# One loop over all experts, with the next expert's down blocks staged and moved by GpSimd

**Trace summary.** One profiled execution on the slowest core, in us unless ns is written; L12 is line 12 of the kernel. 1 busy time (PEld: TensorE's weight loads), 2 busy tenths in 40 slices (PEclk: granted clock), 3 DMA queues, 4 the chain that ended last, 5 costly groups with the idle time before them and its releaser, 6 DMA issues.

```text
span 1281.6 us, 21966 instructions
## 1 busy us (share of the span) xinstructions
PE 1108.4 (86%) x7288; PEld 463.7 (36%) x7289; DVE 416.6 (33%) x1295; ACT 194.3 (15%) x427; POOL 44.0 (3%) x27
## 2 busy tenths in 40 slices
PE   4999998976858888679979998999999979869986
PEld 0667664643223223223323332333333323223332
DVE  2133635434215222223233224233223323322233
ACT  2323242122101000011101111011111101101100
POOL 0141110002000000000000000000000000000000
PEclk8998997986979989999999999999999999988988
DMA  9963218730979999999999999999999999999992
GB/s 379 344 232 119 91 68 326 280 131 26 395 313 423 422 422 422 422 422 422 421 422 422 421 423 422 421 422 422 422 422 421 422 422 422 422 422 422 421 421 104
DMA packets 76889, 454.99 MB, mean 355 GB/s; under 512 B 9868, under 2 KB 14732, under 8 KB 24524
## 3 DMA queue, kind: packets, MB, share of 16 engines
q1 hardware_dynamic: 70304, 449.76, 85.6%
q10 hardware_dynamic: 6540, 4.60, 1.3%
HBM read 451.17 MB, written 3.17 MB: 355 GB/s over the span
## 4 chain that ended last, share of the span: by engine, by line
PE 58%; DMA 26%; issue 5%; SPq 5%; DVE 4%; ACT 2%; DVEq 0%; POOL 0%; ACTq 0%
DMA ring<-w_gu 20%; PE psum L907 12%; PE psum L941 11%; PE psum L593 6%; PE psum L900 4%; SPq L507 4%; DMA ring<-w_down 4%; PE psum L978 3%; PE psum L862 3%; PE psum L802 3%; PE psum L897 2%; PE psum L602 2%; DMA ring<-w_ada 2%; PE psum L557 2%; PE psum L870 1%
## 5 line engine op out<-in xcount | busy, mean ns | idle before, releaser
L907 PE MATMUL psum<-ring,work 128*32 128x512 f32 (+1 forms) x1792 | 328.8, 632 | 46.2 <-DMA ring<-w_gu 39.1
L941 PE MATMUL psum<-ring,work 128*32 128x256 f32 (+1 forms) x1760 | 205.8, 470 | 22.5 <-issue 11.2
L1699 DVE SCALAR_TENSOR_TENSOR x<-psum,tiny,x 128x256 f32<-128x256 f32 (+1 forms) x512 | 155.2, 376 | 203.0 <-PE psum L978 203.0
L907 PEld LDWEIGHTS psum<-ring,work 128*32 128x32 f32 (+1 forms) x1792 | 84.1, 126 | 247.1 <-issue 141.1
L1668 DVE TENSOR_SCALAR work<-csb 96x128 bf16<-96x128 f32 x64 | 15.4, 280 | 406.3 <-PE psum L907 337.5
L1050 ACT ACTIVATE work<-psum 128x256 f32<-128x256 f32 (+5 forms) x215 | 88.2, 430 | 336.8 <-PE psum L941 210.7
L941 PEld LDWEIGHTS psum<-ring,work 128*32 128x32 f32 (+1 forms) x1760 | 78.3, 123 | 134.6 <-issue 100.1
L1305 ACT ACTIVATE work<-work 128x128 f32<-128x128 f32 (+2 forms) x64 | 24.2, 378 | 574.3 <-DVE work L1683 574.3
L593 PE MATMUL psum<-h,ring 128*128 128x320 f32 x320 | 91.9, 445 | 1.2 <-ACT h L1085 1.2
L978 PE MATMUL psum<-work 32*128 32x320 f32 (+1 forms) x576 | 79.6, 478 | 4.7 <-issue 3.3
L593 PEld LDWEIGHTS psum<-h,ring 128*128 128x128 f32 x320 | 62.3, 196 | 27.4 <-issue 3.7
(11 more groups left out here) (213 smaller groups left out, 704.8 us busy)
## 6 DMA issues: line engine op xcount, KB each, us to landing
ring<-w_gu SPq DMA_DIRECT2D x256, 1024.0 KB, 25.7
ring<-w_down SPq DMA_DIRECT2D x128, 1024.0 KB, 23.4
ring<-w_ada SPq DMA_DIRECT2D x12, 2048.0 KB, 9.0
ring<-w_in SPq DMA_DIRECT2D x7, 2048.0 KB, 30.4
ring<-w_out SPq DMA_DIRECT2D x2, 2048.0 KB, 11.1
x<-xT SPq DMA_DIRECT2D x1, 1280.0 KB, 6.0
yT<-x SPq DMA_DIRECT2D x2, 640.0 KB, 4.1
work<-b_exp ACTq DMA_DIRECT2D x3, 384.0 KB, 16.5
```

The costliest lines, as they stand in the source:

```text
L907: last = mm(o, xg[:, kk, 0:m], cols(ring[:, kk, :]), start=False, stop=kk == KD - 1)
L941: last = mm(o, actT[:, kk, cols], ring[:, GU_UNITS + kk // 2, c1_:c1_ + n], start=False, stop=kk == 7)
L1699: last = stt(x[:, f, cols], bank[SPREAD_BANKS[u]][:, cols], mod[:, 40 + f, sq_:sq_ + 1], x[:, f, cols], ALU.mult, ALU.add)
```

**Old kernel.**

| | us |
|---|---|
| median of 3 runs (1273.98 to 1276.8) | 1274.47 |
| the profiled execution's own time | 1283.42 |
| its span | 1281.6 |
| TensorE (PE) busy | 1108.4 |
| VectorE (DVE) busy | 416.6 |
| ScalarE (ACT) busy | 194.3 |
| GpSimd (POOL) busy | 44.0 |

**Reference program.**

```python
def moe_ffn(h, w_router, b_router, w_gu, b_gu, w_down, b_down):   # 32 experts, top 4
    logits = h @ w_router + b_router
    top_val, top_idx = lax.top_k(logits, 4)
    gates = softmax(top_val)
    # for each expert e, with its tokens tok and their gates:
    xb = h[tok]
    gu = xb @ w_gu[e] + b_gu[e]                  # w_gu[e]: 1024 x 2048, float32
    x_glu, x_lin = split(gu)                     # both clamped at 7
    act = x_glu * sigmoid(1.702 * x_glu) * (x_lin + 1)
    out = (act @ w_down[e] + b_down[e]) * gate   # w_down[e]: 1024 x 1024, float32
    acc[tok] += out
x = x + ga2 * acc
```

**Patch.** All 32 experts run in one loop on TensorE, ScalarE and VectorE. For expert 0 the scatter of "the expert before" works on zeroed buffers and a count of 0; for expert 31 the gather of "the expert after" works on a count of 0 and ranks of -1. On TensorE the loop's head is put at the start of a block of instructions, and one load brings three counts to registers. A stage of 4 blocks is taken from the work area; SyncE fetches the down blocks of experts 1 to 31 to it, and GpSimd copies each to its place in the ring when the block there has been used. The stage is filled for expert 1 once the attention part is through with that memory. Some buffers move to make room.

```diff
+STAGE = DN_UNITS * UNIT
+        stage = work[:, 0:STAGE].rearrange("p (j n) -> p j n", j=DN_UNITS)
+        take4, at4 = region(STAGE)
...
         def passes(eng, start, expert, finish):
             eng.wait_ge(cnt_ready, 1)
             start(0, 0, 0)
-            expert(0, 0, 0, True, False)
             most = eng.value_load(cmaxi[0:1, 0:1], min_val=0, max_val=T)
-            with eng.Fori(1, NE - 1) as e:
+            head = {eng.engine: 0} if eng is nc.tensor else None
+            with nc.Fori(0, NE, engines=[eng.engine], head_slot=head) as e:
                 expert(e, e, 0, False, False)
-            expert(NE - 1, NE - 1, 0, False, True)
             finish(NE - 1, 0)
...
-            for j, (dst, src) in enumerate(expert_units(0)):
-                sp.wait_ge(*used_before(PRE + j // 2 - SLOTS))
-                sp.dma_start(dst, src).then_inc(unit_full[j], 16)
-            def load_expert(e, turn):
-                for j, (dst, src) in enumerate(expert_units(e)):
-                    sp.wait_ge(*used_unit(j, turn - 1))
-                    sp.dma_start(dst, src).then_inc(unit_full[j], 16)
-            with sp.Fori(1, NE) as e:
-                load_expert(e, e)
+            def load_gu(e, turn):
+                for j in range(GU_UNITS):
+                    sp.wait_ge(gu_used, (turn - 1) * GU_UNITS + (j + 1))
+                    sp.dma_start(ring[:, j, :], gu_rows[e, :, j, :]).then_inc(unit_full[j], 16)
+            def load_dn(e, turn):
+                for j in range(DN_UNITS):
+                    sp.wait_ge(unit_full[GU_UNITS + j], turn * 16)
+                    sp.dma_start(stage[:, j, :].rearrange("p (k n) -> p k n", k=2), dn_rows[e, :, j, :, :]).then_inc(stage_full[j], 16)
...
+            sp.wait_ge(state_ps, MLH)
+            sp.wait_ge(sb_stored, 16 * 3)
+            sp.wait_ge(conv_stored, 16 * 2)
+            load_dn(1, 1)
+            load_gu(1, 1)
+            load_dn(2, 2)
+            load_gu(2, 2)
+            with sp.Fori(3, NE) as e:
+                load_gu(e, e)
+                load_dn(e, e)
...
             def expert(turn, e, b, begins, ends):
-                n = count(pe, e)
-                before = None if begins else count(pe, e - 1)
-                after = None if ends else count(pe, e + 1)
-                pe.wait_ge(xg_ready, turn + 1)
-                by_size(pe, n, b, lambda groups: (up_bias(turn, groups), gate_up(0, 3, turn, groups)))
+                if begins:
+                    before, n, after = None, count(pe, e), count(pe, e + 1)
+                else:
+                    before, n, after = [pe.snap(r) for r in counts]
+                at = ahead(turn, b)
+                pe.wait_ge(xg_ready, at + 1)
+                by_size(pe, n, b, lambda groups: (up_bias(at, groups), gate_up(0, 3, turn, groups)))
+                if not ends:
+                    pe.reg_load(counts, cnti[0:1, bass.ds(e + 1, 3)])
...
+            nc.gpsimd.memset(otok[:, 0:256], 0.0).then_inc(otok_ready, 1)
+            nc.gpsimd.memset(spread, 0.0).then_inc(spread_ready, 1)
+            def bring_down(turn):
+                for j in range(DN_UNITS):
+                    g.wait_ge(stage_full[j], turn * 16)
+                    g.wait_ge(dn_used, (turn - 1) * DN_UNITS + (j + 1))
+                    nc.gpsimd.tensor_copy(ring[:, GU_UNITS + j, :], stage[:, j, :]).then_inc(unit_full[GU_UNITS + j], 16)
+            with g.Fori(1, NE) as e:
+                bring_down(e)
```

More of the change, by code:

```diff
@@ L73 @@
 for _n, _w in (("ident", P), ("ones", P), ("blk", P), ("tri", P), ("mask_s", 320), ("mask_i", 320), ("sel", MLH * P),
-               ("iota", CAP), ("stack", NE)):
+               ("iota", CAP), ("stack", NE + 1)):
     CONST[_n] = (_at, _at + _w)
@@ L116, in build @@
         tiny = sb("tiny", [P, 400])
+        rows = sb("rows", [P, 4, T])
         modrow = sb("modrow", [P, 4, P])
@@ L186, in build @@
         sq = mix
-        take4, at4 = region(0)
+        stage = work[:, 0:STAGE].rearrange("p (j n) -> p j n", j=DN_UNITS)
+        take4, at4 = region(STAGE)
         h2p = take4(3, 3, D, dt=BF16)
@@ L196, in build @@
         res = work[:, res_at:res_at + 3 * 512].rearrange("p (a n) -> p a n", a=3)
-        otok = take4(D)
         spread = take4(T)
-        spread_b = take4(T)
         lgT = spread
         pick = take4(3, CAP, dt=BF16)
-        wpick = take4(3, CAP)
-        wpick_b = take4(3, CAP)
-        xtok = h[:].rearrange("p k t -> p (k t)")[:, 0:D]
+        hflat = h[:].rearrange("p k t -> p (k t)")
+        xtok = hflat[:, 0:D]
+        otok = hflat[:, D:2 * D]
+        rflat = rows[:].rearrange("p a t -> p (a t)")
+        wpick, wpick_b = [rflat[:, i * 3 * CAP:(i + 1) * 3 * CAP].rearrange("p (t n) -> p t n", t=3) for i in range(2)]
+        spread_b = rflat[:, 6 * CAP:6 * CAP + T]
         member = take4(3, NE)
         gate = take4(3, NE)
-        rank = take4(3, NE)
+        rank = take4(3, NE + 1)
         lg = take4(3, NE)
@@ L243, in build @@
         cmaxi = tn(1, dt=I32)
-        cnti = tn(NE, dt=I32)
-        rows = sb("rows", [P, 4, T])
+        cnti = tn(NE + 3, dt=I32)
         ld_small = sem("ld_small")
@@ L255, in build @@
         unit_full = [sem(f"unit_full{i}") for i in range(UNITS)]
+        stage_full = [sem(f"stage_full{i}") for i in range(DN_UNITS)]
         v_chain, a_chain, g_chain = sem("v_chain"), sem("a_chain"), sem("g_chain")
@@ L392, in halves @@
             return slice(0, n), slice(n, 2 * n)
[L394 to L400, removed]
+        gu_rows = w_gu.rearrange("o e (k p) n -> (o e) p k n", p=P)
+        dn_rows = w_down.rearrange("o e (j p k) n -> (o e) p j k n", p=P, k=2)
         def used_before(n):
@@ L412, in used_before @@
             return xo_ps, 4 * (n - 2 * ADA) + 4
[L414 to L418, removed]
         def passes(eng, start, expert, finish):
@@ L440, in count, with ahead @@
         def count(eng, e):
-            return eng.value_load(cnti[0:1, bass.ds(e, 1)], min_val=0, max_val=T)
+            return eng.value_load(cnti[0:1, bass.ds(e + 1, 1)], min_val=0, max_val=T)
+        def ahead(turn, b):
+            return turn if isinstance(b, int) else turn + 1
         def by_size(eng, n, b, body):
@@ L498, in _ @@
                     sp.dma_start(early[:, slot], src).then_inc(slot_full[slot], 16)
-            for j, (dst, src) in enumerate(expert_units(0)):
-                sp.wait_ge(*used_before(PRE + j // 2 - SLOTS))
-                sp.dma_start(dst, src).then_inc(unit_full[j], 16)
-            def load_expert(e, turn):
-                for j, (dst, src) in enumerate(expert_units(e)):
-                    sp.wait_ge(*used_unit(j, turn - 1))
-                    sp.dma_start(dst, src).then_inc(unit_full[j], 16)
-            with sp.Fori(1, NE) as e:
-                load_expert(e, e)
+            def load_gu(e, turn):
[6 more added lines that the diff above has]
+                    sp.dma_start(stage[:, j, :].rearrange("p (k n) -> p k n", k=2), dn_rows[e, :, j, :, :]).then_inc(stage_full[j], 16)
+            for j in range(GU_UNITS):
+                sp.wait_ge(*used_before(PRE + j // 2 - SLOTS))
+                sp.dma_start(ring[:, j, :], gu_rows[0, :, j, :]).then_inc(unit_full[j], 16)
+            for j in range(DN_UNITS):
+                sp.wait_ge(*used_before(PRE + (GU_UNITS + j) // 2 - SLOTS))
+                sp.dma_start(ring[:, GU_UNITS + j, :].rearrange("p (k n) -> p k n", k=2), dn_rows[0, :, j, :, :]).then_inc(unit_full[GU_UNITS + j], 16)
+            sp.wait_ge(state_ps, MLH)
[8 more added lines that the diff above has]
+                load_dn(e, e)
             yv = yT.rearrange("(k p) t -> p k t", p=P)
@@ L515, in store_y @@
                 for half in range(2):
-                    sp.wait_ge(acc_ready, turn * 8 + 4 * half + 4)
+                    sp.wait_ge(acc_ready, turn * 8 + 4 * half + 20)
                     sp.dma_start(yv[:, half:KD:2, :], x[:, half:KD:2, :]).then_inc(y_stored, 16)
@@ L524, in _ @@
                     with sp.Fori(0, NE) as e:
-                        load_expert(e, b * NE + e)
+                        load_gu(e, b * NE + e)
+                        load_dn(e, b * NE + e)
                     store_y(b * NE + (NE - 1))
@@ L834, in _ @@
             for tt, (t0, n) in enumerate(TILES):
-                last = mm(bank[7][0:n, tt * NE:(tt + 1) * NE], lgT[:, t0:t0 + n], K("stack"), start=True, stop=True)
+                last = mm(bank[7][0:n, tt * NE:(tt + 1) * NE], lgT[:, t0:t0 + n], K("stack")[:, 0:NE], start=True, stop=True)
             last.then_inc(logit_ps, 1)
@@ L864, in gather, with turn_x @@
                 last.then_inc(gath_ps, 1)
-            def turn_x(turn, groups):
-                pe.wait_ge(xtok_ready, turn + 1)
+            def turn_x(at, groups):
+                pe.wait_ge(xtok_ready, at + 1)
                 for c in range(8 // groups):
@@ L884, in _, with up_bias @@
             PART_A, PART_B = slice(0, 64), slice(64, 96)
-            def up_bias(turn, groups):
```

(87 more changed lines are left out.)

**Effect.** Faster: a run takes 1.1% less time than it did.

The change took 1262.44 us (median of 4 runs, 1260.88 to 1265.66) where the kernel before took 1275.63 us on the same chip (1273.98 to 1278.41): a ratio of 0.9893, 95% interval 0.9869 to 0.9918, so 13.2 us faster. The forecast was 1269 us, 5 us faster.

The account below looks back on a forecast made before the run. From about 380 us the weight stream at 422 GB/s was taken to set the pace. About 4 us from the early fetch plus one us for code gave 1274.5 - 5 = 1269 us, range 1259 to 1281 us.

Parts of the forecast that it names:

- I count one more us of gain: Ahead of expert 2: expert 0's loop pass delays it, code already loaded for expert 1 pulls it forward; net gain one us.
- About 4 us for the early fetch: Expert 1's down blocks land in idle time, worth 9.9 us; a stream pause before expert 3 leaves about 4 us.
- I charge nothing: GpSimd's four copies per expert lie ahead of their use by most of an expert, so they cost 0 us.
- The rival: Copies, empty work or fetches cost TensorE 2.0 us an expert, 1.6 spare; time ends near 1282 us; slower has chance 0.22.
- about even: At the end, the last expert's fresh code goes, an empty gather and the finish's fresh code come; no net change.

**Why the direction was right and the size too small.**

The main cause of the gain is the one loop, and in it that expert 1 no longer runs through code that TensorE has yet to fetch. With the loop alone, no stage and no copies, the kernel took 1266.3 us against 1275.9 us: 9.6 of the 13.2 us. With code of their own for the first and the last expert, as before, and only the loop's head put at the start of a block of instructions, it took 1276.7 us, ratio 1.000; with the loop alone and code of its own for the last expert 1267.4 us. So what counts is that expert 0 goes through the loop. The queue that brings instructions bears this out: between 313 and 345 us, while expert 0 ran, it brought six packets in the kernel before and six in the change; between 345 and 385 us it brought six more in the kernel before, while expert 1 ran, and none in the change. For which engine they came the view does not say.

The two kernels with expert 31 kept apart differ in one more thing that could bear on the time: with expert 0 in the loop, TensorE loads its three counts one expert ahead, and some 25 us in which it waits at the head of the passes for nothing that the profile shows ("issue") are gone. No run takes that away alone. But from 385 us on the stream moves 422 GB/s either way, and the waits for weights grew from 46.0 us (36.9 + 9.1) to 79.3 us (60.6 + 10.2 + 8.5, with the loop alone), so what was freed there became waiting. Ahead of 385 us lie only the heads of experts 1 and 2, 2.0 and 1.9 us in the kernel before.

**The step that failed: "I count one more us of gain" for the code.** The loop alone measured 9.6 us. The prediction saw that TensorE reached expert 2 at 382.5 us because of its own code, and then kept that date as if the loop would hardly move it. Counted from expert 0's start it moved by some 19 us: from the first gate-up matmul of expert 0 to that of expert 2 took 69.2 us in the kernel before, 50.0 in the change, 49.8 with the loop alone. The stalls of expert 1 in before, about 16 us of issue in pieces of up to 5.16 us, fell into its first pass through the loop. The longest, in the timeline of TensorE in the kernel before (start us, us, engine, line, operation, in brackets the idle time before it), up to the head of expert 2:

```profile
356.42 1.45 PE L978 MATMUL psum<-work 64*128 64x320 f32 x8 [2.88 <-issue]
...
368.90 0.69 PE L870 MATMUL psum<-csb,h 128*128 128x128 f32 x2 [3.38 <-issue]
374.75 5.44 PE L941 MATMUL psum<-ring,work 128*32 128x256 f32 x64 [5.16 <-issue]
...
382.32 2.75 PE L907 MATMUL psum<-ring,work 128*32 128x512 f32 x24
```

What they cost is read from the weight stream. In the kernel before with only the loop's head moved to the start of a block of instructions (its profile lies at its median) the stream loses 14.6 us between 313 and 385 us, as 422 GB/s less the rate of each window gives; with the loop alone 5.3 us. Two of these windows, first with only the head moved, then with the loop alone (us, busy us by engine, granted TensorE clock, DMA share, GB/s):

```profile
343.00:355.00 12.00, 8.36 (x60) 2.62 (x60) 3.93 (x16) 0.00 (x0) 0.00 (x0) 0.72 0.66 246
...
365.00:375.00 10.00, 1.43 (x16) 0.77 (x20) 0.00 (x0) 0.02 (x1) 0.00 (x0) 0.50 0.69 283
```

```profile
343.00:355.00 12.00, 11.48 (x123) 4.68 (x119) 7.89 (x30) 3.29 (x8) 0.00 (x0) 1.00 1.01 427
...
365.00:375.00 10.00, 7.66 (x83) 2.69 (x79) 4.29 (x16) 1.91 (x7) 0.00 (x0) 0.83 1.01 422
```

From expert 0's start to the end of the stream those two need 944.1 us (1250 us + 5 us x 234/422 of the last window with weights, less 308.7) and 934.2 us (1240 + 5 x 216/422, less 308.4), and all that follows takes 22.1 and 21.6 us. In this pair 9.9 us of the gain are in the stream, which breaks off for less time, and 0.5 us at the end. The profile of the kernel before itself, of a run some 8 us above the median, splits it otherwise: 940.8 us to the end of the stream (1250 us + 5 us x 338/422, less 313.2) and 27.6 us behind it, with 3.5 us of issue in expert 31's gate-up matmuls. So that part of the gain lies in the stream is shown, 6.6 to 9.9 us; how much lies at the end stays open.

**About 4 us for the early fetch: the size held, in part by luck.** The prediction took 9.9 us for the fetch in idle time and gave some 6 back to a pause of the stream ahead of expert 3's blocks. Against the loop alone the full change is 3.9 us faster; with the stage filled only behind expert 1's gate-up blocks it is 4.3 us slower than the change and as slow as without a stage. The intervals of the three overlap (0.9869 to 0.9918 the change, 0.989 to 0.9943 the loop alone, 0.9907 to 0.9948 the later fill), so the 4 us are a middle figure. The traces, one of each kernel, show what it is made of. Counted from expert 0's start, the stream ends after 934.2 us with the loop alone, 930.7 us with the later fill (1230 us + 10 us x 363/422, less 307.9) and 926.7 us in the change (1230 us + 10 us x 394/422, less 312.6). So the room of four blocks lets the stream end 3.5 us sooner, and the fetch in idle time 4.0 us more. Behind the stream's end 2.5 and 3.0 us go back: what follows takes 24.1 us with the later fill and 24.6 us in the change, against 21.6 us. The forecast had neither the gain of the room nor this loss, and the two nearly cancel. The pause that it argued with was seen with the stage in the old code, at 159 and 176 GB/s between 365 and 385 us; in the change the stream moved 420 to 426 GB/s from 355 to 385 us, and its gap lay earlier, 93 GB/s between 340 and 345 us.

**"I charge nothing" for the copies: wrong, by about 3 us at the end.** They mostly lie ahead of their use: TensorE waited 13.2 us for copied blocks, where it had waited 10.2 us for down blocks with the loop alone. But VectorE is slower beside them. Its instructions of 256 columns from 385 to 1200 us, first in the change (L1719 reads two operands from SBUF, L1715 reads PSUM), then the same two in the kernel with the loop alone; the columns are busy us, mean ns of one, and idle time before:

```profile
L1719 DVE SCALAR_TENSOR_TENSOR work<-work 128x256 f32<-128x256 f32 x26 | 28.7, 1104 | 0.0
L1715 DVE TENSOR_SCALAR work<-psum 128x256 f32<-128x256 f32 x26 | 10.9, 418 | 18.1 <-PE psum L925 18.1
```

```profile
L1707 DVE TENSOR_SCALAR work<-psum 128x256 f32<-128x256 f32 x26 | 10.9, 419 | 19.4 <-PE psum L917 19.4
L1711 DVE SCALAR_TENSOR_TENSOR work<-work 128x256 f32<-128x256 f32 x26 | 10.8, 417 | 0.0
```

417 ns became 1104 where both operands lie in SBUF; the one that reads PSUM stayed at 418. The Trainium skill, page "SBUF — State Buffer", section "Who interferes with whom", says that a VectorE instruction with two SBUF inputs contends with a GpSimd instruction that reads SBUF, and one with a single SBUF input outside the two-port modes does not; the rows agree. TensorE waits 35.0 us for these products in the change and 4.3 us without the copies. In the loop most of that falls into time that it would have spent waiting: its waits for weights and copied blocks are 45.1 us in the change (27.6 + 4.3 + 13.2) and 79.3 us with the loop alone. Behind the last expert nothing hides it: from its last gate-up matmul to the transposes are 5.4 us against 3.1, and the down matmuls that follow took 9.57 us against 7.11. The granted clock was 0.60 from 1240 to 1245 us and 0.72 from there to 1250 us, against 1.00 in both:

```profile
1240.00:1245.00 5.00, 3.65 (x10) 1.37 (x12) 1.11 (x2) 0.77 (x2) 2.35 (x2) 0.60 0.01 2
```

```profile
1240.00:1245.00 5.00, 4.24 (x51) 1.99 (x47) 2.94 (x8) 2.08 (x6) 0.00 (x0) 1.00 0.52 216
```

The first is the change, the second the loop alone, in which TensorE had less of a pause ahead of the down matmuls (3.65 and 4.24 us busy of 5).

**The rival did not come in the change.** It was that copies hold VectorE up and cost TensorE 2.0 us an expert where 1.6 us are spare. The copies cost TensorE 35.0 us of waiting, about 1.1 us an expert, but the 25 us of issue at the head of the passes went too. With the stage in the old code both stood together, 27.1 us for VectorE and 26.1 us of issue, and the waits for weights and copied blocks fell to 19.4 us, from 46.0 us in the kernel before with only the head moved. There the stream did end sooner, in spite of its pause: 935.6 us after expert 0's start (1245 us + 5 us x 90/422, less 310.4) against 944.1 us. But TensorE's last gate-up matmul ended no sooner, 940.2 us after that start against 939.6 us, and the kernel took 1275.1 us, 0.9993 of before. So in that kernel TensorE, and not the stream, set the pace at the end, much as the rival has it.

**At the end "about even" stays open.** The last expert's own code goes, and an empty gather and the fresh code of the finish come. Expert 31 showed 3.6 to 4.7 us of issue in the profiles of the three kernels with code of their own for experts 0 and 31, and 0.5 us in the kernel that keeps only that expert apart, which took 1267.4 us against 1266.3 us with all 32 in the loop, a difference within the spread.

**What the forecast left out:** where the loop's head lies. The change with the head left where it falls, and not put at the start of a block of instructions, took 1572.1 us, 1.2311 of before.

**What to carry to other kernels.**

In a kernel with a steady load stream, look at which pass runs a piece of code first, and whether that pass has code to fetch anyway: expert 1's first pass cost TensorE about 16 us of stalls while the stream was running, and expert 0's pass through the same loop 4.6 us in the change, of which 2.4 us fell into the running stream. Why the second is so much cheaper is not shown. When a start date in a sum is set by such stalls, ask whether the change moves the stalls before the date is used. And before handing copies to GpSimd, list the VectorE instructions beside them that read two operands from SBUF, above all in the last iteration, where nothing hides them.

**What the runs showed of the hardware.**

A loop on TensorE that starts at a block's head was fetched once and then ran 32 passes (20 instruction packets in the whole kernel, about 16.4 KB each, and none between 385 and 1240 us); with the same loop from another start some 6 packets a pass came in and the kernel took 310 us more. The Trainium skill, page "Runtime: NRT & Kernel Launch", section "Instruction fetch mechanics", has instructions refilled in blocks of 16 KiB, and a taken branch to code outside the current window of two pages as a stall. The packet size agrees, and so do the stalls of up to 10.9 us with the head left where it falls. The window does not: 6 packets a pass make the loop about six blocks long, an estimate, and from a block's head it ran on without another fetch, so here the measurement stands.

The issue of about 1.8 us, up to 2.3 us, at the head of passes in the old code stayed when the head was placed (25.2 us in 14 waits) and is gone in the kernels that load the three counts one expert ahead. That it stood for loading the counts at the head is the nearest reading; no run tried it alone.
